# Stick-breaking attention heads: three pairs in one pass, mask on VectorE, latent products between the running sums

### What does this kernel compute?

```python
def _stick_breaking_branch(q, k, v):
    ...
    for start in range(0, seq, Q_BLOCK):
        ...
        z = jnp.einsum('bqhd,bkhd->bhqk', q[:, start:end], kp).astype(jnp.float32) * scale
        mask = s_idx[None, :] < t_idx[:, None]
        log_1m = jnp.where(mask, jax.nn.log_sigmoid(-z), 0.0)
        rev = lax.cumsum(log_1m, axis=3, reverse=True)
        after = jnp.concatenate([rev[..., 1:], jnp.zeros_like(rev[..., :1])], axis=-1)
        weights = jnp.where(mask, jnp.exp(jax.nn.log_sigmoid(z) + after), 0.0)
        outs.append(jnp.einsum('bhqk,bkhd->bqhd', weights.astype(vp.dtype), vp))

def _mla_branch(cq, ckv, krope, positions, q_norm_g, w_uq, kv_norm_g, w_ukv):
    ...
    q = (_rms_norm(cq, q_norm_g) @ w_uq).reshape(bsz, seq, MLA_HEADS, MLA_NOPE_DIM + MLA_ROPE_DIM)
    kv = (_rms_norm(ckv, kv_norm_g) @ w_ukv).reshape(bsz, seq, MLA_HEADS, MLA_NOPE_DIM + MLA_V_DIM)
    cos, sin = _rope_cos_sin(positions)
    q_rope = _apply_rope(q[..., MLA_NOPE_DIM:], cos, sin)
    k_rope = _apply_rope(krope[:, :, None, :], cos, sin)[:, :, 0]
    ...
        s = (jnp.einsum('bqhd,bkhd->bhqk', q_nope[:, start:end], k_nope[:, :end])
             + jnp.einsum('bqhr,bkr->bhqk', q_rope[:, start:end], k_rope[:, :end])).astype(jnp.float32) * scale
        probs = jax.nn.softmax(jnp.where(mask, s, -jnp.inf), axis=-1)
```

### What was edited?

The three pairs of heads get buffers and banks of their own (the third set of buffers lies over storage that is used later: `rw_m` and `mla_qT`), so that all scores come first, then all exponentials, all logarithms, all running sums. The mask is added to the scores by VectorE right after their eviction; softplus becomes one VectorE instruction, and the multiplication by the 0/1 mask, and the addition on GpSimd, go. The latent branch's sum of squares moves into slot 39, its square root ahead of slot 39's eviction, and its key products between the running sums; values and queries follow. The RWKV slots are spread anew: slot 40 before the sums, slot 41 after the first two value products, slot 42 after the queries, slot 43 after the latent scores. The roundings and splits of their weights move with them in the queues of ScalarE and VectorE.

```diff
+krA, krB = krope[:, 0:T], krope[:, T:2 * T]
+sbz, sbe, sbs = ([t[:, 0], t[:, 1]] for t in (at_(n, 2 * 768)[:, :].rearrange("p (r h n) -> p r h n", r=2, h=2)
+                                              for n in ("sb_z", "sb_e", "sb_s")))
 rA = at_("ropeA", 2 * T)
 rB = at_("ropeB", 2 * T)
 rope_end = cur[0]
...
+for t, name, off in ((sbz, "sb_z2", names["rw_m"] + 8 * T), (sbe, "sb_e2", names["rw_m"] + 20 * T),
+                     (sbs, "sb_s2", names["mla_qT"])):
+    t.append(at_(name, 768, off=off)[:, :].rearrange("p (h n) -> p h n", h=2))
...
                     .then_inc(*one("pb_ready"))
                 ins = nc.scalar.activation(krA[NOPE:P, :], b[NOPE:P, T:2 * T], ACT.Copy)
             ins.then_inc(*one("att_in"))
+            if i == 5:
+                act.drain()
+                nc.scalar.activation(lat_sq, cqkv[:, :, :], ACT.Square).then_inc(*one("mla_sq"))
+            if i < 6:
+                round_w(s + 2, still, l)
+            if i == 5:
+                nc.scalar.activation(warm_rt[:, :], one_b[:, :], ACT.Sqrt)
+                act.wait_ge(*at("mla_sum", 1, l))
+                nc.scalar.activation(hstat[:, 0, 0:2], PS[:, 5, 0:2], ACT.Sqrt, scale=1.0 / Q_LORA,
+                                     bias=epsb[:, 0:1])
+                nc.scalar.activation(hstat[:, 0, 2:4], PS[:, 5, 2:4], ACT.Sqrt, scale=1.0 / KV_LORA,
+                                     bias=epsb[:, 0:1]).then_inc(*one("mla_rt"))
+                nc.scalar.activation(warm_exp[:, :], one_b[:, :], ACT.Exp)
         def sb_scores(c):
             act.wait_ge(*at("sb_scored", c + 1, l))
-            ps = PS[:, 2 * (c % 2):2 * (c % 2) + 2, 0:384]
-            if c >= 2:
-                act.wait_ge(*at("sb_summed", c - 1, l))
-            nc.scalar.activation(sbz[:, c % 2], ps, ACT.Copy, scale=SB_SCALE).then_inc(*one("sb_z"))
+            nc.scalar.activation(sbz[c], PS[:, 2 * c:2 * c + 2, 0:384], ACT.Copy, scale=SB_SCALE)\
+                .then_inc(*one("sb_z"))
+        def sb_exp(c):
+            act.wait_ge(*at("sb_min", c + 1, l))
+            nc.scalar.activation(sbe[c], sbz[c], ACT.Abs)
             act.drain()
-            nc.scalar.activation(sbe[:, c % 2], sbz[:, c % 2], ACT.Abs)
-            act.drain()
-            nc.scalar.activation(sbe[:, c % 2], sbe[:, c % 2], ACT.Exp, scale=-1.0)
+            nc.scalar.activation(sbe[c], sbe[c], ACT.Exp, scale=-1.0)
         def sb_log(c):
-            act.drain()
-            nc.scalar.activation(sbe[:, c % 2], sbe[:, c % 2], ACT.Ln, bias=one_b[:, 0:1])\
-                .then_inc(*one("sb_ln"))
+            nc.scalar.activation(sbe[c], sbe[c], ACT.Ln, bias=one_b[:, 0:1]).then_inc(*one("sb_ln"))
         def sb_weights(c):
             act.wait_ge(*at("sb_lw", c + 1, l))
-            nc.scalar.activation(sbe[:, c % 2], sbz[:, c % 2], ACT.Exp).then_inc(*one("sb_w"))
+            nc.scalar.activation(sbe[c], sbz[c], ACT.Exp).then_inc(*one("sb_w"))
         def sb_out(c):
             act.wait_ge(*at("sb_y", c + 1, l))
-            nc.scalar.activation(yh[:, 3 + c, :], PS[:, 4 + c, 0:T], ACT.Copy)\
+            nc.scalar.activation(yh[:, 3 + c, :], PS[:, 2 * c, 0:T], ACT.Copy)\
                 .then_inc(*one("sb_yh"))
         def rw_in(i):
...
-            round_w(RW_IN + i + 2, still, l)
-            if i == 4:
-                round_w(RW_IN + 7, still, l)
-        act.drain()
-        nc.scalar.activation(lat_sq, cqkv[:, :, :], ACT.Square).then_inc(*one("mla_sq"))
+        def mla_k(i):
+            act.wait_ge(*at("mla_k", i + 1, l))
+            nc.scalar.activation(kT[0:NOPE, 2 * i:2 * i + 2, :].rearrange("p a b -> p (a b)"),
+                                 PS[0:NOPE, 6, :], ACT.Copy).then_inc(*one("mla_ke"))
         sb_scores(0)
         sb_scores(1)
+        sb_exp(0)
+        sb_scores(2)
+        sb_exp(1)
+        sb_exp(2)
+        act.drain()
         sb_log(0)
+        mla_k(0)
         sb_log(1)
+        sb_log(2)
         rw_in(0)
+        mla_k(1)
         sb_weights(0)
+        sb_weights(1)
+        mla_k(2)
+        round_w(RW_IN + 1, still, l)
+        sb_weights(2)
+        for t in range(TT):
+            act.wait_ge(*at("mla_v", t + 1, l))
+            nc.scalar.activation(vm[:, t, :], PS[:, (6, 1)[t], 0:BW], ACT.Copy).then_inc(*one("mla_kv_ready"))
         sb_out(0)
-        sb_weights(1)
-        sb_scores(2)
-        sb_log(2)
+        sb_out(1)
+        round_w(RW_IN + 2, still, l)
         rw_in(1)
-        sb_out(1)
-        act.wait_ge(*at("mla_sum", 1, l))
-        nc.scalar.activation(hstat[:, 0, 0:2], PS[:, 6, 0:2], ACT.Sqrt, scale=1.0 / Q_LORA, bias=epsb[:, 0:1])
-        nc.scalar.activation(hstat[:, 0, 2:4], PS[:, 6, 2:4], ACT.Sqrt, scale=1.0 / KV_LORA,
-                             bias=epsb[:, 0:1]).then_inc(*one("mla_rt"))
-        sb_weights(2)
-        rw_in(2)
         sb_out(2)
-        rw_in(3)
-        for i in range(PAIRS):
-            act.wait_ge(*at("mla_k", i + 1, l))
-            nc.scalar.activation(kT[0:NOPE, 2 * i:2 * i + 2, :].rearrange("p a b -> p (a b)"),
-                                 PS[0:NOPE, i, :], ACT.Copy)
-        act.wait_ge(*at("mla_v", 1, l))
-        for t in range(TT):
-            nc.scalar.activation(vm[:, t, :], PS[:, 6 + t, 0:BW], ACT.Copy).then_inc(*one("mla_kv_ready"))
         for i in range(PAIRS):
             act.wait_ge(*at("mla_q", i + 1, l))
             nc.scalar.activation(qT[0:NOPE, 2 * i:2 * i + 2, :].rearrange("p a b -> p (a b)"),
-                                 PS[0:NOPE, 3 + (i % 2), :], ACT.Copy).then_inc(*one("mla_qn"))
+                                 PS[0:NOPE, (3, 5, 6)[i], :], ACT.Copy).then_inc(*one("mla_qn"))
+            if i == 0:
+                round_w(RW_IN + 3, still, l)
+        rw_in(2)
...
+        round_w(RW_IN + 4, still, l)
         for r in range(2):
...
                                  scale=MLA_SCALE).then_inc(*one("mla_sc"))
+        rw_in(3)
+        round_w(RW_IN + 5, still, l)
         for r in range(2):
             if r:
+                round_w(RW_IN + 6, still, l)
                 rw_in(4)
             act.wait_ge(*at("mla_sub", r + 1, l))
                     ins = nc.scalar.activation(v, v, ACT.Exp, bias=mla_stat[:, r, c0:c0 + 1],
                                                accum_out=mla_stat[:, r, 6 + c0:7 + c0])
             ins.then_inc(*one("mla_exp"))
+        round_w(RW_IN + 7, still, l)
...
         split(ATT_IN + 1, still, l)
         ada(46, still, l)
         ada(47, still, l)
-        for s in range(ATT_IN, RW_IN):
+        for s in range(ATT_IN, RW_IN - 1):
...
-        mask2 = const(C_SBM).unsqueeze(1).unsqueeze(1).broadcast_to([P, 2, 2, P])
+        least = const(C_MIN).unsqueeze(1).unsqueeze(1).broadcast_to([P, 2, 2, P])
         def diag(t):
             return t.rearrange("p h (b n) -> p h b n", b=3)[:, :, 0:3:2, :]
+        def sb_mask(c):
+            dve.wait_ge(*at("sb_z", c + 1, l))
+            V.tensor_tensor(diag(sbz[c]), diag(sbz[c]), least, ALU.add).then_inc(*one("sb_min"))
         def sb_soft(c):
-            dve.wait_ge(*at("sb_z", c + 1, l))
-            if c >= 2:
-                dve.wait_ge(*at("sb_summed", c - 1, l))
-            V.tensor_scalar(sbs[:, c % 2], sbz[:, c % 2], 0.0, None, ALU.max)
-            dve.drain()
             dve.wait_ge(*at("sb_ln", c + 1, l))
-            V.tensor_tensor(sbs[:, c % 2], sbs[:, c % 2], sbe[:, c % 2], ALU.add)
-            dve.drain()
-            V.tensor_tensor(diag(sbs[:, c % 2]), diag(sbs[:, c % 2]), mask2, ALU.mult)\
-                .then_inc(*one("sb_sp"))
+            V.scalar_tensor_tensor(sbs[c], sbz[c], 0.0, sbe[c], ALU.max, ALU.add).then_inc(*one("sb_sp"))
         def sb_lw(c):
             dve.wait_ge(*at("sb_summed", c + 1, l))
-            dve.wait_ge(*at("sb_min", c + 1, l))
-            V.tensor_tensor(sbz[:, c % 2], sbz[:, c % 2], PS[:, 2 * (c % 2):2 * (c % 2) + 2, 0:384],
-                            ALU.subtract).then_inc(*one("sb_lw"))
+            V.tensor_tensor(sbz[c], sbz[c], PS[:, 2 * c:2 * c + 2, 0:384], ALU.subtract).then_inc(*one("sb_lw"))
         def sb_lo(c):
...
-        def rw_in(i):
-            split(RW_IN + i + 2, still, l)
-            if i == 4:
-                split(RW_IN + 7, still, l)
-            rw_mix(i)
-        sb_soft(0)
-        sb_soft(1)
-        rw_in(0)
-        sb_lw(0)
-        sb_lw(1)
-        sb_lo(0)
-        sb_soft(2)
-        rw_in(1)
-        sb_lo(1)
         dve.wait_ge(*at("mla_rt", 1, l))
         V.reciprocal(hstat[:, 1, 0:4], hstat[:, 0, 0:4]).then_inc(*one("mla_rinv"))
-        sb_lw(2)
-        rw_in(2)
-        sb_lo(2)
+        sb_mask(0)
+        sb_mask(1)
         dve.wait_ge(*at("mla_rb", 1, l))
         for c in range(3):
-            rb = PS[:, 4 if c < 2 else 5, 0:T]
+            rb = PS[:, 6, 0:T] if c < 2 else PS[:, 6, T:2 * T]
             gcol = V_QN + c if c < 2 else V_KVN
             V.scalar_tensor_tensor(cqkv[:, c, :], cqkv[:, c, :], vec[:, gcol:gcol + 1], rb,
```

(191 more changed lines are left out.)

2 lines of the change are left out of this document (1 added, 1 removed).

### What did one profiled run look like?

How to read it: one execution, slowest core, us unless ns; L and a number is a source line. 1 busy time by engine, 2 the same in 40 slices (tenths; PEclk the granted TensorE clock), 3 DMA queues, 4 the chain that set the end, 5 groups by cost and what they waited for, 6 DMA issues and landing times.

```text
span 1518.0 us, 28716 instructions
## 1 busy us (share of the span) xinstructions
PE 1377.5 (91%) x11953; PEld 1272.9 (84%) x11953; DVE 1014.2 (67%) x1327; ACT 650.8 (43%) x943; POOL 229.5 (15%) x256
## 2 busy tenths in 40 slices
PE   1899999978899999999989999897888999999997
PEld 1899978967689988999879998796777898799986
DVE  5777768557555776776677676765656378757756
ACT  2443335465623435443353333536364243643433
POOL 2123200030030001232003230102101100022300
PEclk9999999999999999999999999999899999999999
DMA  8998875824302856997769896792441085599852
GB/s 291 308 291 260 297 259 172 228 56 121 102 4 83 279 167 197 266 267 255 247 205 285 247 299 238 223 243 63 111 112 30 3 241 214 165 273 272 276 208 99
DMA packets 354073, 301.81 MB, mean 199 GB/s; under 512 B 19871, under 2 KB 295344, under 8 KB 353968
## 3 DMA queue, kind: packets, MB, share of 16 engines
q1 hardware_dynamic: 353968, 300.36, 65.7%
HBM read 299.28 MB, written 1.05 MB: 198 GB/s over the span
## 4 chain that ended last, share of the span: by engine, by line
PE 74%; DVE 13%; ACT 6%; DVEq 3%; issue 2%; DMA 1%; ACTq 1%; SPq 0%
PE PS L1520 16%; PE PS L1468 15%; PE PS L1470 14%; PE PS L1469 14%; DVE wl L914 3%; DVE ada_acc L1002 3%; ACT wh L603 3%; PE PS L1891 2%; PE PS L1550 2%; DVE x L961 1%; DMA raw<-in_mix_w_in 1%; DVEq L987 1%; PE PS L1557 1%; PE PS L1510 1%; DVEq L960 1%
## 5 line engine op out<-in xcount | busy, mean ns | idle before, releaser
L603 ACT ACTIVATE wh<-raw 128x1024 fp32r<-128x1024 f32 (+1 forms) x400 | 396.6, 1038 | 604.7 <-PE PS L1470 428.0
L914 DVE TENSOR_TENSOR wl<-raw,wh 128x1024 fp32r<-128x1024 f32 (+1 forms) x400 | 474.2, 1226 | 260.4 <-ACT wh L603 260.4
L1468 PE MATMUL PS<-h_hi,wh 128*128 128x256 f32 x2128 | 608.3, 286 | 26.5 <-DVE h_lo L936 14.1
L1469 PE MATMUL PS<-h_lo,wh 128*128 128x256 f32 x2128 | 600.1, 282 | 0.0
L1470 PE MATMUL PS<-h_hi,wl 128*128 128x256 f32 x2128 | 599.6, 282 | 0.0
L1468 PEld LDWEIGHTS PS<-h_hi,wh 128*128 128x128 f32 x2128 | 409.4, 192 | 31.4 <-issue 24.5
L1469 PEld LDWEIGHTS PS<-h_lo,wh 128*128 128x128 f32 x2128 | 411.3, 193 | 0.6 <-issue 0.5
L1470 PEld LDWEIGHTS PS<-h_hi,wl 128*128 128x128 f32 x2128 | 408.8, 192 | 0.0
L1002 DVE SCALAR_TENSOR_TENSOR ada_acc<-ada_w_ring,cact,ada_acc 128x512 f32<-128x512 f32 x280 | 217.9, 778 | 23.8 <-issue 0.9
L1374 POOL CAST hid_hi<-hf 128x256 fp32r<-128x256 f32 x88 | 64.9, 738 | 432.6 <-DVE hf L973 432.6
L1520 PE MATMUL PS<-wh,hid_hi 128*128 128x512 f32 x320 | 101.8, 399 | 0.0
(11 more groups left out here) (306 smaller groups left out, 1568.3 us busy)
## 6 DMA issues: line engine op xcount, KB each, us to landing
raw<-in_ffn_w_in SPq DMA_DIRECT2D x176, 512.0 KB, 5.4
ada_w_ring<-in_ada_w SPq DMA_DIRECT2D x160, 512.0 KB, 5.2
raw<-in_mix_w_in SPq DMA_DIRECT2D x90, 512.0 KB, 6.4
raw<-in_ffn_w_out SPq DMA_DIRECT2D x44, 1024.0 KB, 5.9
raw<-in_branch_w SPq DMA_DIRECT2D x8, 1024.0 KB, 8.2
raw<-in_mix_w_out SPq DMA_DIRECT2D x8, 1024.0 KB, 4.9
gate_row<-in_ada_b SPq DMA_DIRECT2D x6, 512.0 KB, 6.8
raw<-in_mix_w_in SPq DMA_DIRECT2D x2, 1024.0 KB, 6.2
```

The source lines that it names most:

```text
L603: nc.scalar.activation(wh[:, s % 2, h * n:(h + 1) * n], raw[:, s % 4, h * n:(h + 1) * n], ACT.Copy).then_inc(*one("w_hi"))
L914: V.tensor_tensor(wl[:, s % 2, h * n:(h + 1) * n], raw[:, s % 4, h * n:(h + 1) * n], wh[:, s % 2, h * n:(h + 1) * n].bitcast(F32), ALU.sub ...
L1468: M(out, wh[(slice(None),) + wsl], rhs_h, start=start, stop=False, skip_group_check=True)
L1469: M(out, wh[(slice(None),) + wsl], rhs_l, start=False, stop=False, skip_group_check=True)
```

### What were the times without the change?

| what | us |
|---|---|
| median of 3 executions | 1522.95 |
| lowest, highest | 1521.99, 1523.30 |
| the profiled execution's own time | 1519.81 |
| span of its trace | 1518.0 |
| PE (TensorE matmul) busy | 1377.5 (91%) |
| DVE (VectorE) busy | 1014.2 (67%) |
| ACT (ScalarE) busy | 650.8 (43%) |
| POOL (GpSimd) busy | 229.5 (15%) |
| chain that ended last: PE, DVE, ACT shares | 74%, 13%, 6% |

### Did it help?

The edit saved 2.7% of the run time.

The changed kernel takes 1481.4 us (median of 4, 1476.78 to 1484.66) against 1523.12 us (1521.99 to 1528.63): a ratio of 0.9729, interval 0.9705 to 0.9754. It is faster by 41.7 us. The prediction said 1499, with a lowest value of 1489: the direction was right, the size too small.

What follows compares the result with a forecast made beforehand. The prediction took TensorE's in-order queue, idling for others, as the bound: 19 us of waits plus 5 us of clock make 24 us, 1523 - 24 = 1499 us, 8 times in 10 between 1489 and 1512.

Steps and rivals of the forecast that it cites:

- What bounds the stage: Between slot 39 and the latent scores, TensorE's in-order queue idles for other engines, 30.0 us over both layers.
- The waits that remain: Between slot 39 and the latent scores, 5.5 us a layer of TensorE waits stay, 11 for both, so 19 us go.
- The slot 41 term: 2.5 us a layer stay at slot 41, its rounding behind the third key eviction and its split (3.42 us before) after.
- The clock: Granted clock averaged 0.92 over this stretch, a loss of about 6.8 us a layer; 2.5 us back in each, 5 in all.
- That the scores start without the krope eviction: TensorE's first scores no longer wait behind the krope eviction, a wait of 6.1 us over both layers.
- "Off the path" for the mask: VectorE sheds the maximum and the masking product but takes the mask from GpSimd; off the path, no time counted.

### Why the prediction fell short

**Main cause.** The kernel gained 41.7 us (1523.1 to 1481.4). In the two profiled executions the stage from slot 39 to the first turned probabilities gave 36.9 of 40.0 us: TensorE idled 24.7 us less there, and its work took 12.2 us less, most of it through the clock (0.92 and 0.89 before, 0.98 after; eight small products fewer are in it too). In the kernel before the clock fell to 0.50 in four places in each layer's stage, each time in or just behind a wait of 2.5 to 3.5 us; in the changed kernel it fell in one, at the end of a wait of 2.4 us. TensorE's queue was reordered so that weight slots stand where other engines' chains have to run. The part that is dearest to undo is slot 42 behind the latent queries, where it covers VectorE's rotation of them. With that slot alone moved ahead of the queries the kernel took 1496.5 us, and the stage 15.3 us longer: TensorE waited 4.4 us a layer for the rotated queries, and then ran the latent scores at 0.50 of its clock. (The kernel before waited 3.0 us a layer for these rotations, so this is a price in the new order, not a share of the gain.)

**What bounds the stage: right.** The prediction said that TensorE's in-order queue waits for others there. The waits and the windows agree: the waits fell by 24.6 us and the idle time by 24.7.

**The waits that remain: too many.** The prediction took 30.0 us of waits and left 11: 1.5 us a layer for ScalarE's chain before the first sum, 2.5 for the weights of slot 41, 1.5 for the rotation. Measured were 2.4 for the first sum; 0.7 for bank 7, which had no term; 0.7 at most for a weight slot; and nothing for the rotation. Of the 30.0 us, 23.8 went and not 19. The slot 41 term was the worst: its split was priced at 3.42 us, as it had run beside GpSimd, and takes 2.35 us in the changed kernel, where GpSimd is idle meanwhile.

**Two waits left out of the sum.** The first gate slot had waited 3.2 us a layer for its split weights and now at most 0.7; all waits for split weights fell from 6.4 to 2.6 us over both layers. The waits for turned probabilities rose from 4.1 to 8.1 us; the first of them in each layer is now 2.6. The two changes, -3.8 and +4.0 us, cancel. With the weights of both gate slots rounded and split together again, as before, the gate slot waited 3.1 us, the stage was 3.5 us longer and the kernel took 1488.6 us.

**The clock: the step that failed.** The prediction counted 5 us back of some 14 that the stage had lost (6.8 a layer), without a reason for that share. The stage's work became 12.2 us shorter. This term missed by 7.2 us and the waits, 19 for 24.7, by 5.7; 3.1 us came from outside the stage. Together that is the difference between 24 us and the measured 40.0. Either term alone at its measured size would have brought the sum into the range (1492 or 1493). Three things went wrong with the clock. The loss was read in the first layer, at 0.92, and the second stood at 0.89, with 3.0 us more of work. A gap was priced at hardly more than its length. And the forecast did not ask which waits the clock fell behind: windows of 4 us around three of the falls in the first layer of the kernel before (behind the wait of 3.5 us for the first sum, of 3.0 for bank 7 and of 3.2 for the gate slot) and around the only one in the changed kernel show it; columns are stretch, its length, busy time of each engine, granted clock, DMA share, GB/s.

```profile
308.00:312.00 4.00, 1.93 (x9) 1.70 (x10) 3.56 (x4) 3.90 (x6) 1.52 (x1) 0.88 0.01 4
312.00:316.00 4.00, 3.72 (x20) 3.20 (x19) 3.92 (x4) 0.95 (x1) 2.72 (x2) 0.69 0.00 0
...
324.00:328.00 4.00, 1.64 (x16) 1.42 (x12) 0.56 (x1) 3.80 (x4) 0.00 (x0) 1.00 0.01 2
328.00:332.00 4.00, 3.36 (x17) 3.37 (x18) 3.79 (x4) 3.98 (x6) 2.06 (x1) 0.57 0.00 0
...
370.00:374.00 4.00, 1.50 (x7) 1.53 (x8) 3.36 (x4) 4.00 (x7) 1.27 (x2) 0.81 0.00 0
374.00:378.00 4.00, 3.62 (x21) 2.89 (x20) 3.92 (x7) 3.05 (x13) 0.00 (x0) 0.76 0.84 227
```

```profile
308.00:312.00 4.00, 2.38 (x8) 2.11 (x9) 2.79 (x3) 3.18 (x5) 0.74 (x1) 0.68 0.00 0
312.00:316.00 4.00, 4.00 (x22) 3.12 (x20) 0.95 (x1) 1.73 (x2) 0.78 (x2) 0.89 0.00 0
```

The fourth fall comes as the krope wait ends, from 297.4 us on. Three of four falls went in that layer, and three quarters of 6.8 us are 5 a layer, an estimate of 10 in both where 5 were forecast. That gaps bring the clock down was tested in the kernel before: with spare products in the waits for the first sum, bank 7, the third pair's values and the gate slot it no longer fell behind these, the stage's clock rose to 0.94 and 0.96, and the kernel took 1520.6 us with 172 products more, ratio 0.9971 (0.995 to 0.9992). In the changed kernel with slot 42 moved, 4.4 us of gap brought 3.2 us of slower work behind it. The price is not the same for each gap: with the three key products moved behind the sums (1487.8 us) TensorE idled 5.8 us more over both layers, the clock fell once a layer as in the changed kernel, and its busy time did not rise (129.7 us). Nor does each gap of one length bring a fall: in the kernel before the 2.5 us for the rotation brought none in the first layer and one in the second, and the 3.0 us before the first sum none in the second. What decides between equal gaps these runs do not show.

The Trainium skill, "TensorE: Matmul & The Clock Gate", section "What's actually happening", says that the array's clock is gated by how busy TensorE has recently been. The trace of the kernel with slot 42 moved agrees: the granted clock goes from 1.00 to 0.72 and 0.50 in the windows that hold the 4.4 us gap and follow it, and is 1.00 in the same place with the gap covered.

**That the scores start without the krope eviction: a gain that does not add.** The prediction took 6.1 us for it. In the kernel before, that one edit alone gave a ratio of 0.9996 (0.9974 to 1.0017): ScalarE reached the first scores only 0.8 us earlier (10.6 us after the end of slot 38 instead of 11.5), behind a rounding of 2.0 us, that eviction and the squares, and TensorE's wait only moved behind the scores. It is a gain together with moving the rounding and the squares away; with the rounding and the krope wait put back into the changed kernel the stage was 5.5 us longer and the kernel took 1487.3 us.

**"Off the path" for the mask: wrong, small.** The prediction gave the mask and the fused softplus no term. With both put back (three VectorE instructions, and the mask on GpSimd) the wait before the first sum grew from 2.4 to 3.6 us a layer, the stage by 4.2 us (1.8 of it slower work), and the kernel took 1490.0 us (ratio 0.9767, interval 0.9732 to 0.9802, which overlaps that of the changed kernel).

**All three pairs in one pass: not a cause.** With the third pair apart again, in the changed order, the kernel took 1482.9 us (ratio 0.9716, 0.9678 to 0.9754), though ScalarE worked 3.1 us more a layer. Its stage was 1.4 us shorter, but TensorE idled 1.0 us more there; the clock did not fall inside the stage and fell right behind it instead. The kernel before had the third pair apart too; there bank 7's eviction stood behind that pair's exponentials and logarithm on ScalarE, and TensorE had nothing to do meanwhile (3.0 us a layer). The Trainium skill, "ScalarE: Activation LUTs", section "Table sets: the hidden batching unit", advises to batch calls by table set. Here this saves two loads of 1.28 us a layer on ScalarE, and the time did not show it: the third pair's passes now stand ahead of the first logarithm, and the first sum waits 2.4 us for the chain instead of 0.7.

**What stays open.** Single parts undone add to 32.6 us beside the 36.9 gained; the rest is interaction or the clock's own scatter, which moved equal stages by up to 3.5 us. The windows also end where a new wait begins: behind the 2.6 us for the first turned probabilities the clock fell in neither layer of the changed kernel, and behind the 2.4 us there it fell in both layers with the mask, the key products or the third pair put back. Outside the stage the clock scatters as well: the stretch behind the second stage, with the same products, took 405.3 us in the kernel before, 403.2 in the changed one, and 407.7 and 407.8 with the key products or the third pair moved. So the 3.1 us gained outside the stage are no effect of the change that these runs show, and apart from slot 42 the parts are told apart by their windows and waits, not by their times. Among the parts of the new order that no run undid alone are slot 43 behind the latent scores and the latent norm inside slot 39.

### What carries over to other kernels?

Before summing the waits of an in-order queue, follow each back to the chain that it stands on: a wait taken away ahead of a busy engine comes back at the next thing that this engine owes. A long gap on TensorE costs more than its length, because the work behind it may run at half the clock, so look at the granted clock in fine windows behind each gap. Put independent bulk work into TensorE's queue exactly where another engine has a chain to run (here the rotations, 7.6 us from the first to the last); where that work stands was worth more (15.3 us for slot 42) than the shortening of the chain that was undone here (4.2 us for mask and softplus).

### What was not expected of the hardware?

GpSimd and VectorE hold each other up. With mask and softplus put back, VectorE's addition of 128x768 took 0.96 us alone and 1.87 us when GpSimd's masked addition of 1.51 us ran beside it. In the kernel before a pair of 1024-column splits took 3.42 us beside GpSimd, and GpSimd's masked addition, begun 0.16 us after them, 2.18 us; in the changed kernel the pair took 2.35 us with GpSimd idle. The Trainium skill, "SBUF — State Buffer", section "Summary: rules for kernel authors", says that of a VectorE operation with two SBUF inputs and a GpSimd operation that reads SBUF the second to issue blocks until the first has finished. The trace agrees: the slow addition began at 310.48 us and ended at 312.35, 0.82 us after GpSimd's end at 311.53. In that run no wait of TensorE came of it.

ScalarE loaded a table between the last exponential and the first logarithm of the pass, in the changed kernel:

```profile
305.44 0.85 ACT L733 ACTIVATE sb_e<-sb_e 128x768 f32<-128x768 f32 x1
306.34 1.28 ACT L736 ACT_TABLE_LOAD   x1
307.64 0.93 ACT L736 ACTIVATE sb_e<-sb_e,small_cols 128x768 f32<-128x768 f32 x1
```

The Trainium skill, "ScalarE: Activation LUTs", section "What ACT_TABLE_LOAD costs", gives about 1283 ns for the load itself, and the trace agrees with 1.28 us. The section "Table sets: the hidden batching unit" of the same page of the Trainium skill names a set that holds both functions, so that they need one load; in this program they did not share one, so here the measurement decides.
